# Context ahead of x: the modulation in two halves of the features, all context products first

## The diff under test

The two context tiles are loaded ahead of the modulation weights. The `w_mod` blocks are taken in the order of column chunks 0, 2, 1, 3, so that shift and scale of features 0 to 511 are done after four blocks and those of features 512 to 1023 after eight; the narrow context product of the first half stands between them, on PE, ACT and DVE. Then come both wide context products, with the `x` norm started behind the first and x's transposes put into the second (two after each part). The context's `nv` rows are written to rows 1 and 3 of `ST[0]`, with no wait for the store of the keys, which reads rows 0 and 2. The rotation tables are loaded earlier, the `x` rows and the router later; one half of a query weight block is loaded behind two late modulation blocks. On VectorE the first late column sum stands ahead of a weight remainder, one remainder stands behind the first square of the query norm, and the next one behind the rotation. The diff, cut:

```diff
+CHUNKS = (0, 2, 1, 3)
 STORES_1 = [("ctx_kv", 0, 2 + 2 * NC), ("ctx_nk", 1, 4), ("ctx_nv", 0, NC), ("nk", 0, 4), ("q", 1, 4),
...
             def mod_unit(m):
-                load(MW[m], t["w_mod"][0][m % 2 * UN:(m % 2 + 1) * UN, m // 2 * UN:(m // 2 + 1) * UN]
+                load(MW[m], t["w_mod"][0][m % 2 * UN:(m % 2 + 1) * UN, CHUNKS[m // 2] * UN:(CHUNKS[m // 2] + 1) * UN]
                      .rearrange("(k p) n -> p k n", p=P), MW_SEM[m])
...
-            for m in range(4):
-                mod_unit(m)
             for i in range(NC):
                 load(CTX[i], t["ctx"][0, i * P:(i + 1) * P, :], "ctx_landed")
-            for m in range(4, 7):
+            for m in range(4):
                 mod_unit(m)
             w = t["w_in"][0]
             sp.wait_ge(sems["mod_used"], 1)
-            mod_unit(7)
             unit(w[0:UN, 512:768], 256)
+            mod_unit(4)
+            mod_unit(5)
             sp.wait_ge(sems["mod_used"], 2)
             unit(w[UN:2 * UN, 512:768], 256)
+            mod_unit(6)
+            mod_unit(7)

             def tokens_in(first):
                 for i in (first, first + 1):
                     load(X[:, i, :], t["x"][0, i * P:(i + 1) * P, :], "x_landed")
-            sp.wait_ge(sems["mod_used"], 6)
-            tokens_in(0)
             unit(w[0:UN, 1280:1280 + UN])
-            sp.wait_ge(sems["mod_used"], 7)
-            tokens_in(2)
-            unit(w[UN:2 * UN, 1280:1280 + UN])
-            load(WR, t["w_router"].rearrange("(k p) e -> p k e", p=P), "wr_landed")
             load(RC, t["k_ropec"], "tab_landed")
             load(RS, t["k_ropes"], "tab_landed")
             load(GQ, row(t["q_norm_g"][0], HD), "tab_landed")
             load(GK, row(t["k_norm_g"][0], HD), "tab_landed")
+            unit(w[UN:2 * UN, 1280:1280 + UN])
+            sp.wait_ge(sems["mod_used"], 6)
+            tokens_in(0)
+            sp.wait_ge(sems["mod_used"], 7)
+            tokens_in(2)
+            load(WR, t["w_router"].rearrange("(k p) e -> p k e", p=P), "wr_landed")
             load(MSK[:], t["k_colmask"], "tab_landed")
...
             blk(w, 1792)
-            blk(w, 0)
+            unit(w[0:UN, 0:UN])
             late_unit(0)
             late_unit(1)
+            unit(w[UN:2 * UN, 0:UN])
             blk(w, 1280)
...
-            def vv(dst, s, nt):
+            def vv(dst, s, nt, rows=range(NT)):
                 nh = dst.shape[0]
                 return [(dst[:, i * P:(i + 1) * P, :].rearrange("h p d -> p h d"),
-                         ST[s][:, i, 0:nh * HD].rearrange("p (h d) -> p h d", h=nh)) for i in range(nt)]
+                         ST[s][:, rows[i], 0:nh * HD].rearrange("p (h d) -> p h d", h=nh)) for i in range(nt)]
...
             store(STORES_1, "ctx_nk", qk(kT_d[8:16, :, S:KEYS], 1))
-            store(STORES_1, "ctx_nv", vv(v_d[8:16, S:KEYS, :], 0, NC))
+            store(STORES_1, "ctx_nv", vv(v_d[8:16, S:KEYS, :], 0, NC, (1, 3)))
             store(STORES_1, "nk", qk(kT_d[8:16, :, 0:S], 0))
...
                 pe.wait_ge(sems[MW_SEM[m]], 16)
-                if m % 2 == 0 and i >= 2:
-                    pe.wait_ge(sems["mod_sum"], i - 1)
+                if m == 6:
+                    pe.wait_ge(sems["mod_sum"], 3)
                 for k in range(UK):
-                    mm = pe.matmul(BK[i % 2][32 * k:32 * k + 32, :], CZ[:, m % 2 * UK + k, :], MW[m][:, k, :],
+                    mm = pe.matmul(MOD_BANK[i][32 * k:32 * k + 32, :], CZ[:, m % 2 * UK + k, :], MW[m][:, k, :],
                                    start=m % 2 == 0, stop=m % 2 == 1, skip_group_check=True)
...
                         for i in range(NC):
-                            mm = pe.transpose(CXT[half][:, k * C + i * P:k * C + (i + 1) * P],
+                            mm = pe.transpose(CXT[4 * half + k][:, i * P:(i + 1) * P],
                                               CTN[:, i, (4 * half + k) * P:(4 * half + k + 1) * P], IDN[:])
                     mm.then_inc(sems["norm_tr"], 1)
-            for m in range(4):
-                mod_product(m)
-                if m == 2:
-                    mod_column(0)
+            mod_product(0)
+            mod_product(1)
+            context_turned()
+            mod_product(2)
+            mod_column(0)
+            mod_product(3)
+            mod_column(1)
             mod_product(4)
-            mod_column(1)
+            unit(cx, 0, "T", 256, True, False, 2, "norm_lo")
             mod_product(5)
-            context_turned()
             mod_product(6)
             mod_column(2)
             mod_product(7)
             mod_column(3)
+            unit(cx, 4, "T", 256, False, True, 2, "norm_lo")
             T.skip("norm_free", NK // 2)
-            blk(cx, "T", 256, 2, "norm_lo")
-            pe.wait_ge(sems["norm_xn"], T.next("norm_xn", NT))
-
-            def x_turned(k0):
-
-                def go(j):
-                    k = k0 + j
-                    if k >= 2:
-                        pe.wait_ge(sems["norm_free"], T.next("norm_free"))
-                    for i in range(NT):
-                        c0 = (k % 2) * 512 + i * P
-                        mm = pe.transpose(TP[:, c0:c0 + P], XN[:, i, k * P:(k + 1) * P], IDN[:])
-                    mm.then_inc(sems["norm_tr"], 1)
-                return go
-            unit(cx, 0, "F", UN, True, False, each=x_turned(0))
-            unit(cx, 4, "F", UN, False, True, each=x_turned(4))
-            pe.wait_ge(sems["norm_free"], T.next("norm_free", 2))

             def keys_turned(j):
                 if j == 0:
                     pe.wait_ge(sems["tm_ready"], T.next("tm_ready"))
                     turn("sink", cols_of(TM), NC, 1)
-            unit(cx, 0, "T", UN, True, False, 2, each=keys_turned)
-            unit(cx, 4, "T", UN, False, True, 2)
+            unit(cx, 0, "F", UN, True, False)
+            unit(cx, 4, "F", UN, False, True, each=keys_turned)
+
+            def x_turned(k0):
+
+                def go(j):
+                    if k0 + j == 0:
+                        sunk()
+                        pe.wait_ge(sems["norm_xn"], T.next("norm_xn", NT))
+                    for k in (k0 + 2 * j, k0 + 2 * j + 1):
+                        if k >= 2:
+                            pe.wait_ge(sems["norm_free"], T.next("norm_free"))
+                        for i in range(NT):
+                            c0 = (k % 2) * 512 + i * P
+                            mm = pe.transpose(TP[:, c0:c0 + P], XN[:, i, k * P:(k + 1) * P], IDN[:])
+                        mm.then_inc(sems["norm_tr"], 1)
+                return go
+            unit(cx, 0, "T", UN, True, False, 2, each=x_turned(0))
+            unit(cx, 4, "T", UN, False, True, 2, each=x_turned(4))
             blk(h, "T", ready="norm_lo")
+            pe.wait_ge(sems["norm_free"], T.next("norm_free", 2))
             blk(h, "F")
...
-            def context_split(k):
-
-                if k < 4:
-                    src = SC[:, k * C:(k + 1) * C]
-                    act.activation(cH[:, k, :], src, ACT.Identity, scale=AF[:, 1, k:k + 1], bias=MOD[:, k, 1:2]).then_inc(
-                        sems["norm_hi"], 1)
-                    if k >= 2:
-                        act.wait_ge(sems["norm_lo"], T.at("norm_lo", k - 1))
-                    act.activation(F[:, 1, k % 2 * C:(k % 2 + 1) * C], src, ACT.Identity,
-                                   scale=AF[:, 1, k:k + 1], bias=MOD[:, k, 1:2]).then_inc(sems["norm_free"], 1)
-                else:
-                    act.wait_ge(sems["cs_val"], 2 + k - 3)
+            def context_split(k0):
+
+                act.wait_ge(sems["mod_out"], 2 + k0 // 2)
+                own = lambda k: dict(scale=AF[:, 1, k:k + 1], bias=MOD[:, k, 1:2])
+
+                def rounded(k):
+                    act.wait_ge(sems["cs_val"], 2 + k0 // 2 + k - k0 + 1)
                     act.activation(cH[:, k, :], F[:, 0, k % 2 * C:(k % 2 + 1) * C], ACT.Copy).then_inc(sems["norm_hi"], 1)
+
+                def direct(k):
+                    act.activation(F[:, 1, k % 2 * C:(k % 2 + 1) * C], CXT[k], ACT.Identity, **own(k)).then_inc(
+                        sems["norm_free"], 1)
+                act.activation(cH[:, k0 + 2, :], CXT[k0 + 2], ACT.Identity, **own(k0 + 2))
+                rounded(k0)
+                rounded(k0 + 1)
+                direct(k0 + 2)
+                act.activation(cH[:, k0 + 3, :], CXT[k0 + 3], ACT.Identity, **own(k0 + 3))
+                direct(k0 + 3)
+            context_squares()
             sums_out(0)
             sums_out(1)
-            context_squares()
-            sums_out(2)
-            sums_out(3)
             narrow_hi()
             act.wait_ge(sems["norm_tr"], T.next("norm_tr", 2))
-            act.wait_ge(sems["mod_out"], NMOD)
-            for k in range(NK):
-                context_split(k)
-                if k == 3:
-                    narrow_hi()
+            context_split(0)
+            sums_out(2)
+            narrow_hi()
+            sums_out(3)
```

(127 more changed lines are left out.)

## What the kernel has to compute

```python
m = jax.nn.silu(c) @ w_mod[l] + b_mod[l]            # 1024 -> 6 * 1024
sh1, sc1, g1, sh2, sc2, g2 = [t[:, None, :] for t in jnp.split(m, 6, axis=-1)]
mc = jax.nn.silu(c_ctx) @ w_mod[l] + b_mod[l]
csh1, csc1, cg1, csh2, csc2, cg2 = jnp.split(mc, 6, axis=-1)
h = rms_norm(x, norm1_g[l]) * (1.0 + sc1) + sh1
hc = rms_norm(xc, norm1_g[l]) * (1.0 + csc1) + csh1
...
gq, gk, gv, nq, nk, nv, fu, cu, gl = jnp.split(h @ w_in, PROJ_SPLITS, axis=-1)
cgq, cgk, cgv, cnq, cnk, cnv, cfu, ccu, cgl = jnp.split(hc @ w_in, PROJ_SPLITS, axis=-1)
# of the context only cgk, cgv (256 columns together), cnk and cnv (512 each) are used
q = apply_rope(rms_norm(gq.reshape(B, S, GQA_HEADS, HEAD_DIM), q_g), cos, sin)
kc = rms_norm(cgk.reshape(B, C, GQA_KV_HEADS, HEAD_DIM), k_g)
```

## The kernel as it stood

| | before |
|---|---|
| measured time, median of three | 2624.76 us |
| the profiled execution's own time | 2629.16 us |
| its span in the trace | 2627.1 us |
| PE busy in the span | 2476.4 us (94%) |
| DVE / ACT busy | 1886.7 us (72%) / 1264.7 us (48%) |
| PE busy, granted clock in 50 to 60 us | 0.00 us, 0.62 |
| PE busy, granted clock in 60 to 70 us | 9.49 us, 0.70 |
| PE busy, granted clock in 70 to 80 us | 8.20 us, 1.00 |
| PE busy, granted clock in 90 to 100 us | 5.61 us, 1.00 |
| PE busy, granted clock in 140 to 150 us | 5.75 us, 0.89 |

### Its profile

How to read it: one execution, slowest core, us unless ns; L and a number is a source line. 1 busy time by engine, 2 the same in 40 slices (tenths; PEclk the granted TensorE clock), 3 DMA queues, 4 the chain that set the end, 5 groups by cost and what they waited for, 6 DMA issues and landing times.

```text
span 2627.1 us, 31364 instructions
## 1 busy us (share of the span) xinstructions
PE 2476.4 (94%) x11683; PEld 1954.4 (74%) x11683; DVE 1886.7 (72%) x2685; ACT 1264.7 (48%) x1767; POOL 153.0 (6%) x186
## 2 busy tenths in 40 slices
PE   5899999999987999999699899999999999999998
PEld 3786877777876878887576667888887676788886
DVE  3465576786867989998639875876672887586678
ACT  3432365555433777787433364443353336543343
POOL 0110000000000111110101000000000100000000
PEclk7999999999998999999799999999999999999999
DMA  7467535454433999999424433222323343232231
GB/s 257 152 205 262 147 103 158 139 139 148 176 129 143 367 373 371 360 359 339 151 90 144 133 101 130 97 67 95 128 71 105 117 150 113 94 103 95 96 128 40
DMA packets 229581, 431.86 MB, mean 164 GB/s; under 512 B 63380, under 2 KB 86435, under 8 KB 229442
## 3 DMA queue, kind: packets, MB, share of 16 engines
q1 hardware_dynamic: 211978, 386.83, 44.0%
q0 software_dynamic: 17232, 43.02, 4.7%
q10 hardware_dynamic: 232, 0.14, 0.0%
HBM read 399.00 MB, written 46.68 MB: 170 GB/s over the span
## 4 chain that ended last, share of the span: by engine, by line
PE 69%; DVE 12%; DMA 9%; ACT 5%; issue 3%; SPq 1%; POOL 0%; DVEq 0%; ACTq 0%; POOLq 0%
PE BKP L880 34%; PE BKP L1120 5%; DMA W<-in_w_expert_gu_dram 2%; DVE WL L3244 2%; PE SCP L927 2%; PE SCP L928 2%; PE SCP L925 2%; PE BKP L1250 2%; PE BKP L1164 2%; ACT WH L2112 2%; DMA G<-in_w_expert_gu_dram 2%; DMA W<-in_w_expert_down_dram 1%; DVE hL L3244 1%; SPq L383 1%; PE TPP L927 1%
## 5 line engine op out<-in xcount | busy, mean ns | idle before, releaser
L880 PE MATMUL BKP<-hH,WH 128*128 128x512 f32 x736 | 293.2, 398 | 6.0 <-DVE hL L2570 2.7
L880 PE MATMUL BKP<-hL,WH 128*128 128x512 f32 x736 | 287.9, 391 | 0.0
L880 PE MATMUL BKP<-hH,WL 128*128 128x512 f32 x736 | 287.3, 390 | 0.0
L2458 DVE TENSOR_TENSOR WL<-W,WH 128x2048 fp32r<-128x2048 f32 x62 | 142.1, 2292 | 168.7 <-ACT WH L1650 166.8
L1650 ACT ACTIVATE WH<-W 128x2048 fp32r<-128x2048 f32 x62 | 118.7, 1914 | 203.3 <-PE BKP L880 133.0
L880 PE MATMUL BKP<-WH,hH 128*128 128x512 f32 (+2 forms) x448 | 177.1, 395 | 6.7 <-issue 4.4
L880 PEld LDWEIGHTS BKP<-hH,WH 128*128 128x128 f32 x736 | 138.7, 188 | 46.1 <-issue 17.3
L880 PE MATMUL BKP<-WH,hL 128*128 128x512 f32 (+2 forms) x448 | 172.6, 385 | 0.0
L880 PE MATMUL BKP<-WL,hH 128*128 128x512 f32 (+2 forms) x448 | 172.0, 384 | 0.0
L880 PEld LDWEIGHTS BKP<-hL,WH 128*128 128x128 f32 x736 | 138.5, 188 | 29.9
L880 PEld LDWEIGHTS BKP<-hH,WL 128*128 128x128 f32 x736 | 138.8, 189 | 27.3
(11 more groups left out here) (682 smaller groups left out, 6450.9 us busy)
## 6 DMA issues: line engine op xcount, KB each, us to landing
W<-in_w_expert_gu_dram SPq DMA_DIRECT2D x46, 1024.0 KB, 7.4
G<-in_w_expert_gu_dram SPq DMA_DIRECT2D x46, 1024.0 KB, 7.5
W<-in_w_in_dram SPq DMA_DIRECT2D x42, 1024.0 KB, 5.1
W<-in_w_expert_down_dram SPq DMA_DIRECT2D x24, 1024.0 KB, 7.0
G<-in_w_expert_down_dram SPq DMA_DIRECT2D x22, 1024.0 KB, 7.0
X<-in_w_mod_dram SPq DMA_DIRECT2D x18, 1024.0 KB, 7.6
X<-in_w_in_dram SPq DMA_DIRECT2D x16, 1024.0 KB, 7.7
W<-in_w_up_dram SPq DMA_DIRECT2D x16, 1024.0 KB, 5.4
```

The lines of the kernel that those rows point to most:

```text
L880: mm = pe.matmul(BK[j][:, 0:cols], lt, rh, start=start and a == 0, stop=stop and a == len(q) - 1, skip_group_check=True)
L2458: v.tensor_tensor(WL[s][:], W[s][:] if raw is None else raw, WH[s][:].bitcast(F32), ALU.subtract).then_inc(sems["w_lo"], 1)
```

## Expected

TensorE was taken to set the pace whenever it has operands. Removing pauses of 24.6 us, less 2 and 3.3, plus 3 for the clock, gave about 22 us: 2603 us forecast, range 2594 to 2614.

## Timing with the edit

The kernel now needs 1.0% less time.

With the change the kernel takes 2599.5 us (median of four runs, 2596.69 to 2603.97) against 2625.66 us before: a ratio of 0.9899, with a 95% interval of 0.9886 to 0.9912.

What follows compares the result with a forecast made beforehand.

Steps and rivals of the forecast that it cites:

- stood still for 11.6 us: TensorE's wait before the first wide context key product, for x's squaring and norm; claimed to go, leaving 2 us.
- 4.2 us wait of the query transposes: TensorE's wait on VectorE before the query transposes; moving two weight remainders was to remove all 4.2 us.
- four pauses of 24.6 us: TensorE's waits without operands in the first 150 us, claimed to go: 11.6 + 4.4 + 4.4 + 4.2 us.
- 2 and 3.3 us back: Waits expected to remain or arise: 2 us at the first wide context product, 3.3 us at the last two x transposes.
- wait for the wide product's weights: Before the first wide context product: rounding and the 2.29 us remainder of its first weights, put at 2 us.
- last x transposes waited: New wait of the last two x transposes for an evacuation and two splits on ScalarE, some 3.3 us.
- wait for the key evacuation: TensorE's 4.4 us wait, put down to PE overtaking the x splits on ScalarE; claimed to go.
- fewer products at the lower clock: With fewer TensorE pauses in the first 150 us, fewer products run at the lower clock: some 3 us gained.
- the 22 us foreseen: Total gain forecast for the first 150 us: 24.6 us, less 2 and 3.3, plus 3.
- 4.4 us pause before x's first product: Wait ending with the context value evacuation, held by a store from the same tile; other rows were to remove 4.4 us.
- The halves, counted as nothing: Modulation in two halves starts context products earlier, but the same bytes must land and the chain runs twice: 0 us.
- The rival: x lands so late that PE waits for it and the second half in turn: about 2640 us; chance of slower 0.05.

## Afterwards

### Why the prediction was right, and which of its steps missed

**The main cause.** Two changes of order give the gain of 26 us. The first: the context's wide products run while x is loaded and normed, in place of a TensorE that stood still for 11.6 us. With that order alone, put into the old kernel, x's first product started 17.5 us earlier (82.5 against 100.0 us) and the Fourier stage 19.9 us earlier (212.9 against 232.8). The second: VectorE's new order around the query norm. With it undone in the new kernel, the 4.2 us wait of the query transposes came back, and from x's first product to the Fourier stage it took 130.9 us in place of 125.8. Both parts alone, with no halves, rows or new order of loads, took 2601.68 us, 25.4 us less than the old kernel measured beside them (2627.13), against 26.2 us for the whole change. How the gain divides between the two is less sure: the traces give most of it to the first, but by the medians the first alone took off 11.9 us (2611.29 against 2623.17 us), and its trace is of the shortest of its five executions.

**The pauses.** The forecast took four pauses of 24.6 us away and gave 2 and 3.3 us back: 19.3 us. TensorE's idle time up to the Fourier stage fell from 44.2 to 25.1 us: 19.1. It fits part by part: 10.0 us less ahead of the first wide context product (forecast 11.6 less 2), 5.3 us less from there to x's first product (4.4 + 4.4 less 3.3), 4.2 us less before the query transposes (4.2), and 0.4 us more behind them. In the first part two misses cancel by luck: the wait for the wide product's weights was 0.8 us in place of 2, but the narrow product in two halves waited 4.7 us for splits of the context against 3.3 us in one piece, which the forecast had at nothing. The last x transposes waited 2.7 us for two splits on ScalarE in place of 3.3. The wait for the key evacuation went as foreseen.

**The step that missed: the clock.** The forecast had "fewer products at the lower clock, some 3 us", with no working behind the figure. It was 7.2 us: TensorE was busy for 188.6 us up to the Fourier stage before and for 181.4 us after, for the same work, and 5.9 us of that lie behind the first wide context product; ahead of it TensorE waited for x's norm before in any case. This mis-sized term is nearly all of the difference between the 22 us foreseen and the 26.3 that the trace shows. Behind the pauses that went, slow products went too. Before, the 16 query transposes behind the 4.2 us wait took 3.83 us; after, in two groups of eight, 1.09 and 1.14 us. Removing a 4.4 us pause alone, by the rows of the value copy in the old kernel, brought the Fourier stage forward by 6.3 us.

**A cause that was put down wrongly.** The forecast gave the end of the 4.4 us pause before x's first product to the new rows of the value copy, which no longer overlap the store of the keys. In the old order that is true (x's first product at 95.6 in place of 100.0 us with the rows alone). In the new kernel the rows are not needed: with the old rows and the wait for the store put back, the copies still waited for TensorE alone and the kernel took 2598.63 us. The keys are normed and turned in the first wide product now, so their stores are issued 14 us before the value copy (58.10 and 72.71 us in that run). Either part takes the 4.4 us away, and they count once.

**The halves, counted as nothing.** They gave nothing that can be told from the spread. The narrow context product starts 11 us earlier, at 29.05 us in place of 40.46, but ends at 48.4 us in place of 48.9. Its first half runs at the lower clock, and the second half needs a chain of its own (sums, scale, split). The modulation's last column sum stood at 38.6 to 40.8 us in four traces of kernels with the halves and the new order of loads, and at 35.8 to 36.5 us in four without them. With the first half moved behind the modulation, the narrow product ended 0.6 us earlier still (47.8 us), but the first wide product then waited 2.0 us for the remainder of its weights and started no earlier. Kernels without the halves had x's first product at 82.0 and 82.5 us; three traces with them and the same program up to the value copy had it at 79.7, 80.7 and 81.9.

**The rival** (x behind both halves and two weight blocks, so late that TensorE waits again, 2640 us) did not come: x's norm held up TensorE for 0.2 us.

### What to carry to other kernels

When an engine waits for one operand, look for products that need only others and move them ahead; here this was worth more than starting the chain itself earlier, as the narrow product, begun 11 us sooner, ended only 0.5 us sooner. Price a pause of TensorE with the slow products behind it, read from the rows that follow it, and not by its length alone; and see where the trace's record of the clock begins before comparing granted clocks. When two parts of a change could each remove the same wait, credit it once, and ask by undoing one part at a time which of them was needed.

### What the runs showed of the hardware

A pause can cost more than its length. In the kernel before, TensorE stood still for 4.25 us ahead of the query transposes, and the stretch behind it ran at half clock, the 1.2 GHz level (view of stretches):

```profile
150.00:153.50 3.50, 3.50 (x18) 3.13 (x17) 0.00 (x0) 1.79 (x3) 0.00 (x0) 0.50 0.21 81
```

The Trainium skill, page "TensorE: Matmul & The Clock Gate", Part 1 (The HAM clock gate), says that the halved clock is the state of rest and that activity releases it; the granted clock of 0.50 right behind the pause agrees. Behind the 4.4 us pause before x's first product, 96 products took 23.67 us; with that pause removed by the rows alone, 132 products of the same size (the context's last 36 among them) took 29.95 us, that is 21.8 for 96.

It does not cost the same each time. The last x transposes stand behind a pause of 2.26 us both in the kernel with the change and in the old one with the new order of the context products alone. The last four took 1.12 us in the one (first line) and 0.66 us in the other (second line), and the granted clock fell to 0.50 there only in the first:

```profile
79.57 1.12 PE L1050 MATMUL TPP<-IDN,BIG 128*128 128x128 f32 x4 [0.48 <-ACT F L1736]
...
81.81 0.66 PE L1044 MATMUL TPP<-IDN,BIG 128*128 128x128 f32 x4 [0.68 <-ACT F L1730]
```

Splitting a product can move it to the lower clock. The context's narrow product, in one piece, took 8.4 us (40.5 to 48.9 us), its second part at full clock. In two halves with pauses ahead of each it took 5.4 us (29.05 to 34.4) and 5.1 us (43.3 to 48.4), of which only the last three products ran at full clock. With the first half moved behind the modulation, both halves back to back took 7.5 us (40.3 to 47.8 us).
